# Down-projections as seven half-size block products instead of eight, and the feed-forward in three parts

### What does this kernel compute?

```python
def conv_ffn(x, hist, norm_g, w_up, conv_w, w_down):
    gate, val = jnp.split(rmsnorm(x, norm_g) @ w_up, 2, axis=-1)
    gconv, new_hist = causal_dwconv(gate, hist, conv_w)        # width 3
    return (jax.nn.silu(gconv) * val) @ w_down, new_hist
...
    for layer in range(DEPTH):                                 # 2 layers
        ...                                                    # mixer, residual add
        fp, hf = conv_ffn(yp, zero_f, norm_ffn[layer], w_up[layer], conv_ffn_w[layer], w_down[layer])
        yp = yp + fp
        fs, hf = conv_ffn(ys, state_ffn[layer], norm_ffn[layer], w_up[layer], conv_ffn_w[layer], w_down[layer])
        ys = ys + fs
```

### Which lines change?

Hidden tiles, output tiles and token halves are each taken in pairs, so that a product of a pair of hidden tiles (2i, 2i+1), a pair of output tiles and two token halves is a product of 2 by 2 blocks. It is computed by seven block products (the Winograd form of Strassen's algorithm) instead of eight. For that

- VectorE makes four sums of weight blocks for each pair of output tiles (`weight_sum`), and four sums of hidden blocks for each pair of hidden tiles (`tt`); seven versions of the hidden blocks are stored, high and low (`hs_h`, `hs_l`);
- a block product is 3 matmuls for each pair of hidden tiles, 12 in a part of 8 tiles and 9 in a part of 6; it goes to one half bank, and some products go on adding in a bank after VectorE has read it;
- VectorE adds each of the seven products into a quarter of the output pair in `x`, 272 columns at a time (`product_read`), and makes two of the seven low weight parts itself (not in the last part of a layer, nor for the first output pair of a part).

The feed-forward has three parts of 6, 8 and 8 hidden tiles. Some buffers lie elsewhere, and the slots and semaphores are counted by phase.

```diff
-HALF = (12, 10)
+PARTS = (6, 8, 8)
+FOLD = 4
+FOLD_BANKS = ((0, 1, 2), (4, 5, 3))
...
+    def by_vector(self, p):
+        return () if self.last or p == 0 else (2, 4)
...
+    def freed(self, p, b):
+        if p == 0:
+            return self.before.slab(self.before.turns - 1, b // 2) + 1
+        return self.block(p - 1, b) + 1
...
-        h_h, hh_at = place("h_h", [P, HALF[0], T], F32R)
-        h_l, hl_at = place("h_l", [P, HALF[0], T], F32R)
+        hs_h, _ = place("hs_h", [P, KP, 7, HT], F32R)
+        hs_l, _ = place("hs_l", [P, KP, 7, HT], F32R)
...
+            def folded_low(pd, p, b):                     # GpSimd
+                if b in pd.by_vector(p):
+                    return
+                pool.wait_ge(s_hi, pd.block(p, b) + 1)
+                g.tensor_tensor(in_tiles(half_slot(w_l, b, pd.k)), raw_block(pd, p, b),
+                                in_tiles(half_slot(w_h, b, pd.k)).bitcast(F32), ALU.subtract).then_inc(s_lo, 1)
...
+            def weight_sum(pd, p, n):                     # VectorE
+                one, two = pd.slots(p)
+                a11, a12, s2, a21, s1, a22, _ = (raw_block(pd, p, b) for b in range(7))
+                if n == 1:
+                    dve.wait_ge(s_raw[two], pd.loaded(p))
...
+                    V.tensor_tensor(s1, a21, a22, ALU.add).then_inc(s_sum, 1)
...
+            def product_read(pd, p, n):
+                al, de, ga = FOLD_BANKS[p % 2]
+                chunk, half, bank_at, op = ((1, 0, al, ALU.add), (1, 0, de, ALU.add), (0, 0, al, ALU.subtract),
+                                            (0, 1, ga, ALU.add), (0, 1, al, ALU.subtract), (0, 0, ga, ALU.add),
+                                            (1, 1, al, ALU.add))[n]
+                dst = x[:, 2 * p + chunk, half * HT:(half + 1) * HT]
+                dve.wait_ge(s_slab, pd.block(p, n) + 1)
...
+                V.tensor_tensor(dst, dst, banks[:, bank_at, 0:HT], op).then_inc(s_xe if n < 5 else s_xnew, 1)
...
+            def folded(l, part, pd, between):
...
+                for p in range(FOLD):
+                    more, before = p + 1 < FOLD, normed if p else None
+                    between(p)
+                    product_read(pd, p, 0)
+                    if more:
+                        weight_sum(pd, p + 1, 1)
+                        weight_sum(pd, p + 1, 2)
+                    if before:
+                        square_added(before, 2 * p - 2)
+                    product_read(pd, p, 1)
+                    product_read(pd, p, 2)
+                    if more:
+                        weight_sum(pd, p + 1, 3)
+                    product_read(pd, p, 3)
+                    if more:
+                        vector_low(pd, p + 1, 2)
+                    if before:
+                        gained_low(before, 2 * p - 2)
+                    product_read(pd, p, 4)
+                    if more:
+                        weight_sum(pd, p + 1, 4)
...
+                    product_read(pd, p, 5)
...
+                    if more:
+                        vector_low(pd, p + 1, 4)
+                    product_read(pd, p, 6)
...
+                    def turn(i, last=False):              # VectorE, up-projection
+                        chunk(i, 0, last)
+                        V.tensor_tensor(tt[:, 3, :], tmp[:, 0, 0:HT], tmp[:, 0, HT:T], ALU.subtract).then_inc(s_tok, 1)
+                        low_of(i, 0, 1, tmp[:, 0, 0:HT], 1)
+                        low_of(i, 1, 1, tt[:, 3, :], 2)
+                        if last:
+                            dve.wait_ge(s_sl, l * FC + PART0[part] + 2 * i + 1)
+                            for n in (1, 2, 3):
+                                weight_sum(pd, 0, n)
+                        chunk(i, 1, last)
+                        V.tensor_tensor(tt[:, 0, :], tmp[:, 0, HT:T], tmp[:, 1, HT:T], ALU.subtract).then_inc(s_tok, 1)
+                        dve.wait_ge(s_tok, i * 4 + (tb + 2))
+                        V.tensor_tensor(tt[:, 1, :], tt[:, 0, :], tmp[:, 0, 0:HT], ALU.subtract).then_inc(s_tok, 1)
+                        low_of(i, 2, 2, tmp[:, 1, :], 3)
+                        dve.wait_ge(s_tok, i * 4 + (tb + 3))
+                        V.tensor_tensor(tt[:, 2, :], tt[:, 1, :], tmp[:, 1, 0:HT], ALU.add).then_inc(s_tok, 1)
+                        low_of(i, 4, 2, tt[:, 0:2, :].rearrange("p s t -> p (s t)"), 4)
+                        low_of(i, 6, 1, tt[:, 2, :], 5)
...
+                    def between(p):
+                        if p == 0 and part == LASTP:
+                            V.tensor_copy(tail_f[:, :, 2:FT].rearrange("p c (b t) -> p c b t", b=NB), ext_f[:, :, :, NT:])\
+                             .then_inc(s_tail, 1)
...
+            def product(pd, p, n, hb):                    # TensorE
+                al, de, ga = FOLD_BANKS[p % 2]
+                out = banks[:, (al, de, al, ga, al, ga, al)[n], 0:HT]
+                at, event = ((0, 1), (2, 3), (5, 4), (4, 4), (1, 2), (6, 5), (3, 3))[n]
+                pe.wait_ge(*low_done(pd, p, n))
...
+                if n in (2, 4, 5, 6):
+                    pe.wait_ge(s_xe, pd.add0 + NEWS * p + {2: 1, 4: 3, 5: 4, 6: 5}[n])
+                for i in range(pd.k // 2):
+                    if p == 0:
+                        pe.wait_ge(s_hlo, hb + NEWS * i + event)
+                    tile = slice(i * P, (i + 1) * P)
+                    wh, wl = half_slot(w_h, n, pd.k)[:, tile], half_slot(w_l, n, pd.k)[:, tile]
+                    for m, (w, v) in enumerate(((wh, hs_h), (wh, hs_l), (wl, hs_h))):
+                        ins = mm(out, w, v[:, i, at, :], start=n in (0, 1, 3) and i == 0 and m == 0,
+                                 stop=i == pd.k // 2 - 1 and m == 2, skip_group_check=n in (2, 4, 5, 6))
+                ins.then_inc(s_slab, 1)
```

More of the change, by code:

```diff
@@ L26 @@
 FC = DFF // P
[L27 removed]
+PARTS = (6, 8, 8)
+PART0 = (0, 6, 14)
+LASTP = len(PARTS) - 1
+KP = max(PARTS) // 2
+FOLD = 4
+NEWS = 5
+FOLD_BANKS = ((0, 1, 2), (4, 5, 3))
 CA, CF, CC = 3, 3, 31
@@ new lines, with __init__, block, slots @@
+class Folded:
+    folded, residual = True, True
+    def __init__(self, name, slab0, lo0, load0, group0, low0, add0, sum0, k, last):
+        self.name, self.slab0, self.load0, self.group0 = name, slab0, load0, group0
+        self.lo0, self.low0, self.add0, self.sum0, self.k = lo0, low0, add0, sum0, k
+        self.last = last
+        self.slab1, self.group1 = slab0 + 7 * FOLD, group0 + 2 * FOLD
+        self.add1, self.sum1 = add0 + NEWS * FOLD, sum0 + 4 * FOLD
+        self.lo_after, self.low_after = {}, {}
+        lo, low = lo0, low0
+        for p in range(FOLD):
+            for b in range(7):
+                if b in self.by_vector(p):
+                    low += 1
+                    self.low_after[p, b] = low
+                else:
+                    lo += 1
+                    self.lo_after[p, b] = lo
+        self.lo1, self.low1 = lo, low
+        self.before = self.then = None
+    def by_vector(self, p):
+        return () if self.last or p == 0 else (2, 4)
+    def block(self, p, b):
+        return self.slab0 + 7 * p + b
+    def freed(self, p, b):
+        if p == 0:
+            return self.before.slab(self.before.turns - 1, b // 2) + 1
+        return self.block(p - 1, b) + 1
+    def slots(self, p):
+        return 2 * (p % 2), 2 * (p % 2) + 1
+    def loaded(self, p):
+        return 16 * (self.load0 + p // 2 + 1)
@@ L102, in plan, with enter @@
 def plan():
-    phases, slab = {}, 0
+    phases, order = {}, []
+    at = dict(slab0=0, lo0=0)
+    load, low, add, total = 0, 0, 0, 0
     groups = {False: 0, True: DC}
[L105 to L112, removed]
+    def enter(p):
+        if order:
+            p.before, order[-1].then = order[-1], p
+        order.append(p)
+        phases[p.name] = p
+        at.update(slab0=p.slab1, lo0=p.lo1)
+        groups[p.residual] = p.group1
+        return p
@@ new lines, in plain, with ffn @@
+    def plain(name, turns):
+        nonlocal load
+        residual = name in ("out", "pw2")
+        enter(Phase(name, load0=load, group0=groups[residual], turns=turns, per_group=1, residual=residual, **at))
+        load += 0 if name == "gates" else turns
+    def ffn(l):
+        nonlocal load, low, add, total
+        for part, k in enumerate(PARTS):
+            plain(f"up{l}{part}", k // 2)
+            p = enter(Folded(f"down{l}{part}", load0=load, group0=groups[True], low0=low, add0=add, sum0=total, k=k,
+                             last=part == LASTP, **at))
+            load, low, add, total = load + FOLD // 2, p.low1, p.add1, p.sum1
@@ L113, in plan @@
+    for name, turns in (("qkv", 3), ("gates", 3), ("out", 2)):
+        plain(name, turns)
+    ffn(0)
+    plain("pw1", 4)
+    plain("pw2", 2)
+    ffn(1)
     return phases
@@ L369, in build @@
             at += n
+        END = f"down0{LASTP}"
         XN = dict(init=0, **{p.name: p.group0 for p in order if p.residual})
[L372 to L377, removed]
```

(123 more changed lines are left out.)

336 lines of the change are left out of this document (221 added, 115 removed).

### What does the profiler show before the change?

The page is one execution under the profiler, slowest core; times in us unless marked ns, Lnnn a source line. Parts: engine busy times, 40 slices in busy tenths (PEclk is TensorE's granted clock), DMA queues, the critical chain, the costliest instruction groups (busy, mean ns, idle before and its releaser), DMA issues.

```text
span 1461.8 us, 34670 instructions
## 1 busy us (share of the span) xinstructions
PE 1395.3 (95%) x14005; PEld 1299.8 (89%) x14005; DVE 720.4 (49%) x1256; ACT 479.2 (33%) x706; POOL 596.9 (41%) x329
## 2 busy tenths in 40 slices
PE   6998998988999999999999999988999999999998
PEld 5896767767999999999999977757999999999998
DVE  5646888874535443024442376667365430144411
ACT  4375333322333222222223321227433321222221
POOL 3322333322426554445543364422255554355441
PEclk9999999999999999999999999999999999999999
DMA  6417899979323222333312566542223323332122
GB/s 185 130 54 243 296 327 322 366 270 307 94 64 96 86 79 87 94 89 90 90 57 69 143 164 157 148 115 60 69 87 90 90 76 90 101 87 86 54 84 74
DMA packets 246246, 192.56 MB, mean 132 GB/s; under 512 B 12129, under 2 KB 205106, under 8 KB 246058
## 3 DMA queue, kind: packets, MB, share of 16 engines
q1 hardware_dynamic: 244561, 188.31, 41.9%
q10 hardware_dynamic: 1181, 1.44, 0.4%
q0 software_dynamic: 400, 1.32, 0.3%
HBM read 173.03 MB, written 6.04 MB: 122 GB/s over the span
## 4 chain that ended last, share of the span: by engine, by line
PE 74%; DVE 3%; issue 2%; ACT 1%; DMA 0%; POOL 0%; SPq 0%; ACTq 0%; DVEq 0%; POOLq 0%
PE banks L1810 64%; PE banks L2243 2%; PE banks L2076 2%; PE banks L1827 1%; PE banks L2015 1%; PE banks L1957 1%; PE banks L2192 1%; DMA u_sh<-u 0%; DVE k_grp L1300 0%; SPq L610 0%; ACTq L1106 0%; PE banks L2048 0%; PE banks L1965 0%; PE banks L2246 0%; DVE sb L1363 0%
## 5 line engine op out<-in xcount | busy, mean ns | idle before, releaser
L683 POOL TENSOR_TENSOR w_l<-w_raw,w_h 128x1024 fp32r<-128x1024 f32 (+2 forms) x195 | 439.3, 2255 | 411.9 <-ACT w_h L830 397.1
L1810 PE MATMUL banks<-xa_h,w_h 128*128 128x272 f32 x1856 | 388.1, 290 | 4.4 <-DVE tmp L1633 3.3
L1810 PE MATMUL banks<-xa_h,w_l 128*128 128x272 f32 x1856 | 385.2, 289 | 0.0
L1810 PE MATMUL banks<-xa_l,w_h 128*128 128x272 f32 x1856 | 383.6, 288 | 0.0
L1810 PEld LDWEIGHTS banks<-xa_h,w_h 128*128 128x128 f32 x1856 | 292.9, 189 | 6.7 <-issue 5.5
L1810 PEld LDWEIGHTS banks<-xa_l,w_h 128*128 128x128 f32 x1856 | 292.3, 189 | 0.0
L1810 PEld LDWEIGHTS banks<-xa_h,w_l 128*128 128x128 f32 x1856 | 290.4, 189 | 0.0
L830 ACT ACTIVATE w_h<-w_raw 128x1024 fp32r<-128x1024 f32 (+2 forms) x193 | 185.1, 961 | 200.2 <-PE banks L1810 199.9
L1810 PE MATMUL banks<-h_h,w_h 128*128 128x272 f32 x928 | 193.1, 289 | 0.3 <-DVE x L1572 0.3
L1810 PE MATMUL banks<-h_h,w_l 128*128 128x272 f32 x928 | 192.6, 289 | 0.0
L1810 PE MATMUL banks<-h_l,w_h 128*128 128x272 f32 x928 | 191.9, 288 | 0.0
(11 more groups left out here) (302 smaller groups left out, 1650.8 us busy)
## 6 DMA issues: line engine op xcount, KB each, us to landing
w_raw<-in_w_up SPq DMA_DIRECT2D x88, 512.0 KB, 3.7
k_grp<-in_cache_k SPq DMA_DIRECT2D x128, 256.0 KB, 4.4
v_pg<-in_cache_v SPq DMA_DIRECT2D x120, 256.0 KB, 5.1
w_raw<-in_w_in SPq DMA_DIRECT2D x24, 512.0 KB, 6.4
w_raw<-in_w_down SPq DMA_DIRECT2D x32, 384.0 KB, 3.1
w_raw<-in_w_pw SPq DMA_DIRECT2D x24, 512.0 KB, 3.7
w_raw<-in_w_down SPq DMA_DIRECT2D x32, 320.0 KB, 3.0
w_raw<-in_w_out SPq DMA_DIRECT2D x8, 512.0 KB, 5.6
```

Of the source, the lines that this page charges most:

```text
L683: g.tensor_tensor(w_l[:, slot, 0:n], w_raw[:, slot, 0:n], w_h[:, slot, 0:n].bitcast(F32), ALU.subtract).then_inc(s_lo, 1)
L1810: ins = mm(out[:, half, 0:HT], w, v[:, half * HT:(half + 1) * HT], start=first and t == 0 and n == 0, stop=last and t == phase.tiles - 1 a ...
```

### How long did it take before?

| | before |
|---|---|
| time, median of 3 | 1466.68 us |
| span of the profiled execution | 1461.8 us |
| TensorE matmul busy | 1395.3 us (95%) |
| VectorE busy | 720.4 us (49%) |
| ScalarE busy | 479.2 us (33%) |
| GpSimd busy | 596.9 us (41%) |
| chain that ended last, matmuls of the `slab` line (L1810) | 64% of the span |
| granted TensorE clock | 9 tenths or more in all 40 slices |
| `w_raw<-in_w_down` transfers, issue to landing | 3.1 us (384 KB), 3.0 us (320 KB) |

### What was expected?

The prediction took TensorE to bound the feed-forward, busy without a gap: 1466.7 us less 33 saved, plus 20 at the changes and 10 in the rounds, gave 1464 us, range 1447 to 1484.

### Did it help?

Change in run time: +2.3%.

The changed kernel took 1502.75 us (median of 4 runs, 1499.23 to 1504.36) against 1467.68 us before in the same runs: ratio 1.0234, 95% interval 1.0217 to 1.0251. It is slower by 35 us.

A forecast was written before the change was run, and what follows sets the result against it.

The forecast's parts named there:

- 33 us saved: Down-projections of two layers: seven products for eight save 264 matmuls on TensorE's path, 0.125 us each, worth 33 us.
- Nothing lost by three parts in place of two: Feed-forward split: the sum held no cost for having three parts, only for the six changes and the rounds.
- 20 us lost at the six changes: Up- to down-projection: VectorE's first read ends 5 to 6 us after the last up-projection matmul; TensorE stands, 20 us in all.
- Where TensorE stands: At each change: before the third product, whose bank VectorE must first have read; some 3 us, nearly 5 in a last part.
- The tail copy: Change in a layer's last part: a copy of 1712 ns comes ahead of VectorE's read, making TensorE's stand nearly 5 us.
- VectorE's instructions at 1.5 times their length beside GpSimd: SBUF operations of 544 columns: 0.77 us undisturbed, 1143 ns on average beside GpSimd; scaled, VectorE's round is 7.5 to 9 us.
- 10 us lost in the rounds: Rounds of seven products: VectorE's 7.5 to 9 us exceeds 7.9 us with 6 tiles, about even with 8; 10 us lost.
- The strongest way that I named for a slower end: Every round: GpSimd and VectorE slow each other, rounds last as long as VectorE's list; 25 us lost instead of 10, 1479 us.

### Why was the prediction wrong?

I forecast 1464 us, 1447 to 1484; it was 1502.75. The sum was 33 us saved, 20 lost at the six changes from up- to down-projection, 10 lost in the rounds of products.

The main cause of the 35 us: the sums of hidden blocks, and their low parts, make VectorE's list longer than a turn of the up-projection, the time for one pair of hidden tiles (25.5 us for TensorE's 24.0). So VectorE comes late to the end of each of the six parts, and TensorE stands there. With these sums left out, and all else as in the changed kernel, it took 1457.48 us, 45 us less than the changed kernel and 10 less than the kernel before. How the 45 us divide between the sums' own time and the time for which GpSimd holds VectorE up was not measured by a run.

- *33 us saved*, by 264 matmuls fewer. Right: 13741 matmuls against 14005, and they still start 0.125 us apart.
- *Nothing lost by three parts in place of two*, which the sum took for granted. Right: with the parts alone changed the kernel took 1466.07 us against 1467.27.
- *20 us lost at the six changes*, some 3 us each and nearly 5 in a layer's last part. This step failed. TensorE stood 37.3 us in the block products there, about 6 us at each change, and another 3.6 us were added in the up-projections. The step named the right place, and rightly that VectorE's sums and low parts of the last hidden pair come first, but it started VectorE's list too early. It took the moment at which the value tile reached `tmp`, the last step of the up-projection, in the kernel before: at the first down-projection matmul. In the changed kernel that was 5.1 us later at the middle change of layer 0, and the first read of a product ended 10.2 us after that matmul, not the forecast 5 to 6 us. I priced the sums where TensorE would meet them at the end of a part and never in the turns before, where VectorE's busy time was 10.81 us of a turn of 24 and looked like room. I should have added up VectorE's list of a turn with its waits: twice 2.3 us for silu and its scaling, and what GpSimd costs it. With the sums left out everywhere but in the last turn the kernel took 1474.63 us, with them left out in the last turn alone 1490.48: the earlier turns are worth more than the end.
- *Where TensorE stands.* I had it stand before the third product, for the read. It stood earlier, in the second product, for the low part of the last hidden pair (32.1 us in six waits), and for the read only 5.2 us more.
- *The tail copy*, which I put at 1712 ns ahead of the read in a layer's last part. It took 0.27 and 0.34 us there, and these two changes cost 6.6 and 6.1 us, the others 5.9 to 6.5. This was no part of the miss.
- *VectorE's instructions at 1.5 times their length beside GpSimd*, by which I scaled its lists. The wrong form, an average. A copy of 32 columns that takes 0.18 us alone, and took 0.44 on average before, took 1.4 on average after. Of the sums of 272 columns, those that follow straight on `tmp` took 1.5 on average, where one undisturbed takes 0.44. All 44 of these sums started while an instruction of GpSimd ran and ended 0.29 to 0.35 us after it; 38 of the 44 copies did so and ended 0.03 to 0.12 us after it, and the other six took 0.18. By the Trainium skill, "SBUF — State Buffer", section "Who interferes with whom", VectorE shares a pair of ports with GpSimd, an instruction of VectorE with two inputs in SBUF contends with one of GpSimd that reads SBUF, and the later one waits until the earlier has ended. The same section lets a copy contend too. The trace agrees: the length of what VectorE starts is set by what is left of GpSimd's instruction. By the averages that is 1.1 us more for such a sum and 1.2 for a copy, some 4.7 us in a turn (two of each).
- *The clock*, which the prediction didn't speak of. The granted clock fell to 1.2 GHz behind each change, after TensorE had stood there for some 5 us, and was lower for about 7 us. Filling the wait with 40 other matmuls cut the busy time lost to it there from 16.0 to 6.7 us. But only 1.5 us came back at the first change and 3.0 us in the two stretches from the first to the last value tile of a layer, since TensorE then waited for VectorE; the whole kernel took 1496.72 us, 6 less by the medians, with intervals that overlap. Its being left out is a small part of the miss.
- *10 us lost in the rounds*, the seven products of one output pair, by VectorE's list for them. Too much, and in the wrong place. In a stretch of rounds of 8 tiles TensorE is busy 30.00 us of 30, so VectorE's list did fit. It did not fit in the last part of layer 0, where the next norm joins: four late reads, 3.1 us. One other read was late by 1.9 us. With VectorE's weight sums left out of rounds 2 to 4 the four late reads are gone and the kernel took 1495.47 us, 7 less by the medians, with intervals that overlap. The strongest way that I named for a slower end, rounds as long as VectorE's list, did not come about.

### What carries over to other kernels?

An algorithm that saves products pays in sums, and the sums are paid for where the operand is made, not only where it is used: add up the producing engine's list for one period, with the waits that stand inside it in program order and with the instructions that another engine holds up, and compare it with the period of the engine that bounds the kernel. A busy share of 45% is no slack if the rest is waiting in order. An excess of 1.4 us a turn cost little until the stage ended (3.6 us in the six up-projections); then the bounding engine waited for it at once (37.3 us at the six changes).

### What did the runs show of the hardware?

- The time lost to a low clock behind a wait is not all to be had back. With 40 filling matmuls TensorE had the full clock in the 7 us behind the first change and was busy 5.39 us of them; without them, at 0.53, it was busy 6.26 us, of which the clock lost 3.0. The round of products ended 1.5 us earlier.
- How long a short instruction of VectorE takes beside GpSimd depends on when it starts. The copy of 128 by 32 elements took 0.18 us in 34 of 44 cases before, and in 10 of 44 after. The one at 606.88 took 2.04 us: it started 0.38 us into GpSimd's instruction of 2.38 us and ended 0.04 us after it. So a delay that moves an instruction into one of GpSimd's can make it longer as well.
